# Order of the key and value chunks, place of x's last quarter, and buffers handed to the weight ring in an eight-core encoder block

## The diff under test

Keys and values: the order of the first eight chunks was k0 v0 k1 v1 k2 k3 v2 v3 and is now k0 v0 k1 v1 k2 v2 k3 v3 (the digit is the quarter of x). The last quarter of x is issued behind chunk index 10 instead of 12, and its high and low parts are made one chunk later. The transposes of the keys move from chunk 11 to 14, the sum of x's squares from chunk 6 to 7. The first bias row of the gates is fetched at 27 instead of 10, the second at 38 instead of 43, the GLU bias at 12 instead of 16, and GpSimd spreads them in the order of use. The ring gets the place of the first gate row as one more buffer (`LEFT_GATE_SLOT`), and it and the second gate row's place are released after six used chunks, one of the two high-part buffers after seven; all these waited for eight, or were not in the ring.

```diff
--- before.py
+++ after.py
@@ -72,7 +72,7 @@
 
 def plan_order():
 
-    order = [("k", 0, 0), ("v", 0, 0), ("k", 0, 1), ("v", 0, 1), ("k", 0, 2), ("k", 0, 3), ("v", 0, 2), ("v", 0, 3)]
+    order = [(kind, 0, q) for q in range(DQ) for kind in ("k", "v")]
     order += [("q", n, q) for n in range(2) for q in range(DQ)]
     order += [("glu", n, q) for n in range(DQ) for q in range(DQ)]
     order += [("gate", n, q) for n in range(N_GATE) for q in range(DQ)]
@@ -120,15 +120,15 @@
 N_COLS = _at
 
 
-XT_LOAD_AFTER = {1: 1, 7: 2, 12: 3}
+XT_LOAD_AFTER = {1: 1, 7: 2, 10: 3}
 LOC_LOAD_AFTER = 3
-KV_AT = (None, 1, 3, 4)
+KV_AT = (None, 1, 4, 5)
 LOC_AT = 2
 ROPE_GAIN_AT = 2
 K_AT = 8
 V_STORE_AT = 9
-TURN_K_AT = 11
-KT_STORE_AT = 12
+TURN_K_AT = 14
+KT_STORE_AT = 15
 
 GLU_SIGMOID_AT = (25, 33)
 GLU_PRODUCT_AT = (26, 34)
@@ -142,9 +142,9 @@
 QT_STORE_AT = 20
 Q_SCALE_AT = 21
 PARAMS_LOAD_AT = 1
-BGLU_LOAD_AT = 16
+BGLU_LOAD_AT = 12
 BQK_LOAD_AT = 4
-GATE_LOAD_AT = (10, 43)
+GATE_LOAD_AT = (27, 38)
 
 SCORES_AT = 22
 MAX_AT = SCORES_AT + 1
@@ -250,18 +250,19 @@
 def plan_slots():
 
     return ([(-1, N_CHUNKS)] * N_RING
-            + [(-1, 14), (-1, 15)]
+            + [(-1, 14), (-1, BGLU_LOAD_AT - 1)]
             + [(36, N_CHUNKS)]
             + [(19, 78)]
             + [(61, N_CHUNKS - 14)]
             + [(V_END - 1, N_CHUNKS)] * 2
-            + [(V_END - 1, 41)]
+            + [(V_END - 3, GATE_LOAD_AT[1] - 2)]
             + [(36, N_CHUNKS)]
             + [(42, N_CHUNKS)] * 2
             + [(OUT_C - 1, G_FIN_C - 1)]
-            + [(V_END - 1, N_CHUNKS)] * N_HIGH
+            + [(V_END - 2, N_CHUNKS), (V_END - 1, N_CHUNKS)]
             + [(V_END - 1, V_END - 1)]
-            + [(V_END - 2, TURN_C_AT[0] - 1)])
+            + [(V_END - 2, TURN_C_AT[0] - 1)]
+            + [(V_END - 3, GATE_LOAD_AT[0] - 2)])
 
 
 ATT_SLOT = N_RING
@@ -277,6 +278,7 @@
 HIGH_SLOT = K_SLOT + 1
 LAST_V_SLOT = HIGH_SLOT + N_HIGH
 SQUARES_SLOT = LAST_V_SLOT + 1
+LEFT_GATE_SLOT = SQUARES_SLOT + 1
 
 
 def plan_ring():
@@ -290,6 +292,8 @@
         slot = min((s for s in range(len(free_after)) if c <= last_chunk[s]), key=lambda s: free_after[s])
         if c == V_END - 1:
             slot = LAST_V_SLOT
+        if c == BGLU_LOAD_AT - 1:
+            slot = X_SLOT
         slots.append(slot)
         before.append(None if first[slot] else free_after[slot])
         first[slot] = False
@@ -303,6 +307,7 @@
 RING_SLOT, RING_BEFORE, RING_TURN = plan_ring()
 BIAS_FREE = max(c for c in range(MIX_C + 4 * DQ) if RING_SLOT[c] == BIAS_SLOT) + 1
 GATE_FREE = max(c for c in range(MIX_C) if RING_SLOT[c] == GATE_SLOT) + 1
+LEFT_GATE_FREE = max(c for c in range(MIX_C) if RING_SLOT[c] == LEFT_GATE_SLOT) + 1
 X_FREE = max(c for c in range(MIX_C) if RING_SLOT[c] == X_SLOT) + 1
 ATT_FREE = max(c for c in range(MIX_C) if RING_SLOT[c] == ATT_SLOT) + 1
 G_FIN_FREE = max(c for c in range(N_CHUNKS) if RING_SLOT[c] == K_SLOT) + 1
@@ -355,7 +360,7 @@
         r_gates = (r_kv, r_kv + 8 * KB)
         slot_at = ([r_ring + s * CHUNK * 4 for s in range(N_RING)] + [r_att, r_x, r_x, r_bias, r_cn]
                    + [r_kv_slot, r_kv_slot + 8 * KB, r_gates[1]] + [r_kt, r_v, r_att, r_k]
-                   + [r_high + s * CHUNK * 4 for s in range(N_HIGH)] + [r_v, r_cn])
+                   + [r_high + s * CHUNK * 4 for s in range(N_HIGH)] + [r_v, r_cn, r_gates[0]])
         w_raw = [at(f"w_raw{s}", [CHUNK], F32, o) for s, o in enumerate(slot_at)]
         w_low = [at(f"w_low{s}", [CHUNK], F32R, o) for s, o in enumerate(slot_at)]
         w_high = at("w_high", [N_HIGH, CHUNK], F32R, r_high)
@@ -614,7 +619,11 @@
                     sp.wait_ge(q_turned, 2)
                 elif s == NEAR_SLOT:
                     sp.wait_ge(c_ready, 2)
-                elif KV_SLOT <= s < KT_SLOT:
+                elif s in (GATE_SLOT, LEFT_GATE_SLOT):
+                    sp.wait_ge(chunk_used, V_END - 2)
+                elif s == HIGH_SLOT:
+                    sp.wait_ge(chunk_used, V_END - 1)
+                elif KV_SLOT <= s < GATE_SLOT:
                     sp.wait_ge(chunk_used, V_END)
                 elif s == KT_SLOT:
                     sp.wait_ge(scores_ready, HEADS)
@@ -733,16 +742,16 @@
                 pool.wait_ge(k_ms_ready, t + 1)
                 root(k_rstd[:, heads], k_ms[:, heads]).then_inc(k_rstd_ready, 1)
 
-            pool.wait_ge(bgate_loaded, 16)
-            pool.partition_broadcast(gates[0][0:LOC, :], gates[0][0:1, :], channels=LOC).then_inc(bgate_spread, 1)
             pool.wait_ge(q_ms_ready, 1)
             root(q_rstd[0:MIX, :], q_ms[0:MIX, :]).then_inc(q_rstd_ready, 1)
             pool.wait_ge(bglu_loaded, 16)
             pool.partition_broadcast(glu[0:LOC, :, :].rearrange("p two n -> p (two n)"),
                                      glu[0:1, :, :].rearrange("p two n -> p (two n)"),
                                      channels=LOC).then_inc(bglu_spread, 1)
-            pool.wait_ge(bgate_loaded, 16 * 2)
-            pool.partition_broadcast(gates[1][0:LOC, :], gates[1][0:1, :], channels=LOC).then_inc(bgate_spread, 1)
+            for w in range(2):
+                pool.wait_ge(bgate_loaded, 16 * (w + 1))
+                pool.partition_broadcast(gates[w][0:LOC, :], gates[w][0:1, :],
+                                         channels=LOC).then_inc(bgate_spread, 1)
 
 
             pool.wait_ge(var_copied, 1)
@@ -979,9 +988,7 @@
                     act.dma_start(b_qk[0:1, :], b_in[0:V_G * WIDE].partition_broadcast(1)).then_inc(bqk_loaded, 16)
                 if i in GATE_LOAD_AT:
                     w = GATE_LOAD_AT.index(i)
-                    act.wait_ge(chunk_used, C_OF["v", 0, 2] + 1)
-                    if w == 1:
-                        act.wait_ge(chunk_used, GATE_FREE)
+                    act.wait_ge(chunk_used, (LEFT_GATE_FREE, GATE_FREE)[w])
                     act.dma_start(gates[w][0:1, :], b_in[GATE_G * WIDE + D * w:GATE_G * WIDE + D * w + D]
                                   .partition_broadcast(1)).then_inc(bgate_loaded, 16)
                 if i == V_STORE_AT:
@@ -1461,7 +1468,7 @@
                         pe.matmul(ps, kv_high[half][:, kk, tok], wh, start=start, stop=False)
                         pe.matmul(ps, kv_high[half][:, kk, tok], wl, start=False, stop=False)
                         ins = pe.matmul(ps, kv_low[half][:, kk, tok], wh, start=False, stop=stop)
-                    if c == C_OF["v", 0, 2] and kk == 0:
+                    if c == V_END - 1 and kk == 0:
                         x_total()
                 ins.then_inc(chunk_used, 1)
```

## The computation

```python
h = rmsnorm(x, norm_mix_g)                      # x: 512 x 2048, f32
z = h @ w_in + b_in                             # 2048 -> 8192 columns
q, k, v, cv, gates = jnp.split(z, SPLITS, axis=-1)
q, k = rope(rmsnorm(q)), rope(rmsnorm(k))       # 8 query heads, 4 key/value heads of 128
a = block_attention(q, k, v) @ w_attn_o         # every query sees all 512 positions
c = conv_module(cv) @ w_conv_o                  # GLU, depthwise conv 31, layernorm, silu
x = x + (sigmoid(g_a) * a + sigmoid(g_c) * c) @ w_out
gt, val = jnp.split(rmsnorm(x, norm_ffn_g) @ w_ffn_up, 2, axis=-1)
x = x + (silu(dwconv3(gt)) * val) @ w_ffn_down  # 5632 hidden channels
y = rmsnorm(x, norm_final_g)
```

## Baseline

| | before |
|---|---|
| time, median of 3 runs | 768.37 us (766.97 to 769.3) |
| profiled execution, its own time | 775.98 us |
| its span, slowest core | 773.7 us |
| spans of the 8 cores | 757.7 to 773.7 us |
| TensorE matmul busy | 712.3 us (92%) |
| loaded and stored by DMA | 246.48 MB, mean 319 GB/s |
| weight and x queue | 93.8% of 16 engines |
| VectorE, ScalarE, GpSimd busy | 191.4, 156.6, 33.9 us |

### Profiler output for the unedited kernel

The page is one execution under the profiler, slowest core; times in us unless marked ns, Lnnn a source line. Parts: engine busy times, 40 slices in busy tenths (PEclk is TensorE's granted clock), DMA queues, the critical chain, the costliest instruction groups (busy, mean ns, idle before and its releaser), DMA issues.

```text
span 773.7 us, 9870 instructions; the slowest of 8 cores (757.7 to 773.7 us)
## 1 busy us (share of the span) xinstructions
PE 712.3 (92%) x4256; PEld 299.1 (39%) x4256; DVE 191.4 (25%) x372; ACT 156.6 (20%) x337; POOL 33.9 (4%) x35
## 2 busy tenths in 40 slices
PE   4996999989999999999999997888787899999996
PEld 3875873323333322222334342333232333332353
DVE  4654250236974212312111011010101010101011
ACT  5534161234520153212111001010101010101001
POOL 0310221010010000000000000000000000100000
PEclk9998999999999999999999999999999988888887
DMA  9999639999999999999999999999999999999993
GB/s 264 281 339 332 218 113 302 339 337 339 345 336 341 341 338 327 338 334 332 338 343 330 336 338 339 339 335 335 340 339 338 337 332 341 341 342 335 340 327 100
DMA packets 36189, 246.48 MB, mean 319 GB/s; under 512 B 4258, under 2 KB 5612, under 8 KB 6765
## 3 DMA queue, kind: packets, MB, share of 16 engines
q1 hardware_dynamic: 35008, 244.34, 93.8%
q10 hardware_dynamic: 1138, 1.51, 0.9%
HBM read 245.31 MB, written 0.52 MB: 318 GB/s over the span
## 4 chain that ended last, share of the span: by engine, by line
PE 54%; DMA 28%; issue 14%; DVE 2%; POOL 1%; ACT 1%; SPq 0%; POOLq 0%; DVEq 0%; ACTq 0%
PE bank L1426 27%; DMA w_raw<-w_up_dram 22%; PE bank L1437 8%; PE bank L1461 4%; PE bank L1462 3%; PE bank L1463 3%; DMA g_fin<-g_final_dram 3%; PE bank L1446 3%; PE bank L1683 2%; DMA kv_x<-xt_all_dram 2%; PE bank L1481 1%; DMA w_raw<-w_in_dram 1%; PE bank L1510 1%; PE bank L1529 1%; DVE kv_low L1124 0%
## 5 line engine op out<-in xcount | busy, mean ns | idle before, releaser
L1437 PE MATMUL bank<-w_raw,h_plain 128*66 128x512 f32 x352 | 167.1, 635 | 9.7 <-DMA w_raw<-w_up_dram 9.7
L1426 PE MATMUL bank<-w_raw,loc_xg 128*32 128x512 f32 (+1 forms) x1344 | 149.7, 599 | 2.7 <-DVE glu L1144 2.7
L1683 PE MATMUL bank<-w_raw,f_u 128*64 128x256 f32 x704 | 91.5, 410 | 20.4 <-DMA w_raw<-w_down_dram 20.4
L1437 PEld LDWEIGHTS bank<-w_raw,h_plain 128*66 128x66 f32 x352 | 50.2, 146 | 119.9 <-issue 118.2
L1446 PE MATMUL bank<-w_raw,h_plain 128*64 128x512 f32 x352 | 87.5, 638 | 3.6 <-DMA w_raw<-w_up_dram 3.5
L1426 PEld LDWEIGHTS bank<-w_raw,loc_xg 128*32 128x32 f32 (+1 forms) x1344 | 39.7, 104 | 98.5 <-issue 93.9
L1683 PEld LDWEIGHTS bank<-w_raw,f_u 128*64 128x64 f32 x704 | 51.7, 145 | 59.6 <-DMA w_raw<-w_down_dram 20.6
L1461 PE MATMUL bank<-w_high,kv_high 128*128 128x512 f32 x128 | 52.8, 412 | 18.4 <-DVE w_low L1117 10.0
L1365 DVE TENSOR_SCALAR f_sum<-f_near,par 128x64 f32<-128x64 f32 x44 | 10.8, 310 | 232.3 <-ACT f_near L1051 232.3
L1041 ACT ACTIVATE f_gate<-bank,gate_scale 66x512 f32<-66x512 f32 x11 | 7.5, 682 | 244.6 <-PE bank L1437 244.6
L1463 PE MATMUL bank<-w_high,kv_low 128*128 128x512 f32 x128 | 52.0, 406 | 0.0
(11 more groups left out here) (167 smaller groups left out, 459.3 us busy)
## 6 DMA issues: line engine op xcount, KB each, us to landing
w_raw<-w_up_dram SPq DMA_DIRECT2D x88, 1024.0 KB, 34.4
w_raw<-w_in_dram SPq DMA_DIRECT2D x63, 1024.0 KB, 17.8
w_raw<-w_down_dram SPq DMA_DIRECT2D x43, 1024.0 KB, 34.1
w_raw<-w_out_dram SPq DMA_DIRECT2D x16, 1024.0 KB, 32.4
w_raw<-w_attn_o_dram SPq DMA_DIRECT2D x8, 1024.0 KB, 22.5
w_raw<-w_conv_o_dram SPq DMA_DIRECT2D x8, 1024.0 KB, 24.0
kv_x<-xt_all_dram SPq DMA_DIRECT2D x3, 1024.0 KB, 15.3
kv_x<-xt_all_dram SPq DMA_DIRECT2D x2, 512.0 KB, 7.4
```

The source lines that it names most:

```text
L1426: ins = pe.matmul(bank[2 * home + g % 2][rows, :], tokens[:, k0 + kk, QUARTER * third:QUARTER * third + n], w_raw[RING_SLOT[c]][:, block_c ...
L1437: ins = pe.matmul(ps, tokens[:, k0 + kk, :], w_raw[RING_SLOT[c]][:, block_cols(kk)], start=first and kk == 0, stop=last and kk == KQ - 1)
L1683: ins = pe.matmul(bank[n][OWN * s:OWN * s + OWN, 0:SIDE_W], own[:, kk, :], w_raw[RING_SLOT[c]][:, a:a + SIDE_W], start=False, stop=last an ...
```

## Measured

Run time went down by 1.2%.

| | before | after |
|---|---|---|
| time, median | 768.05 us | 758.79 us |
| ratio, 95% interval | | 0.9877 [0.9858, 0.9895] |
| profiled execution, its own time | 775.98 us | 757.65 us |
| its span, slowest core | 773.7 us | 755.7 us |
| weight and x queue, share of 16 engines | 93.8% | 95.4% |

What follows compares the result with a forecast made beforehand. The prediction took the DMA engines as full from 120 us, so the end follows the bytes still to load and the loss lies before. Sum: 768.4 - 20.2 (hole) + 3 (taken back) = 751 us, range 745 to 760.

Steps and rivals of the forecast that it cites:

- The hole of 20.2 us at 80 to 120 us is filled: At 80 to 120 us, queued loads bridge the whole stretch of slow DMA; up to 20 us of DMA time comes back.
- The count behind it: From slot lists: six used chunks let loads run through chunk 22 (before 20), seven 24 (before 21), eight 28 (before 27).
- TensorE gets 8 us ahead: Before the split weights, the 5.9 us wait vanishes; 42 matmuls, 9.0 us, lost at 60 to 80 us; counted as 8 us.
- the low clock beside it: At 60 to 80 us, 51 matmuls at clock 0.76, against 93 in the next 20 us; claimed to vanish.
- The wait for the GLU bias vanishes: TensorE gains the 2.7 us wait for the GLU bias, now fetched four chunks earlier; part of some 12 us.
- 3 us come back as full buffers: DMA cannot outrun buffers PE frees: PE gains some 12 us, load landing must give 8 of 11.9; 3 us taken back.
- The rival: Keys ready one chunk later hold TensorE; buffers full at 160 to 230 us; 771 us; chance of slower 0.03.

## Review

### Why the direction and range were right and the size was not

**Main cause.** The kernel is 9.3 us faster (768.05 to 758.79 us) because the new order of the first eight chunks keeps TensorE from waiting for x's last quarter, which is wanted one chunk later. In the kernel before, the chain of core 7 ran from that quarter's load over the split of x and of the weights to TensorE (start, length, what):

```profile
56.51 12.26 DMA kv_x<-xt_all_dram
75.29 2.29 DVE w_low L1109
77.63 0.79 PE bank L1461
```

The wait was 5.0 to 8.0 us at its longest over the eight cores, and 60 to 80 us held 48 to 57 matmuls; after the change the wait is gone on every core and the stretch holds 90. TensorE then frees buffers 10 us earlier, and it is for buffers that the loads stand still at 80 to 120 us (DMA share 0.53 before, 1.00 after, means of the cores).

Three variants show it. With the new order, the new place of that load and the bias loads, but without the extra buffer and the early releases, the kernel took 758.13 us, against 757.43 us for the whole change and 766.66 us for the kernel before on the same chip. With that load put back to its old place as well, it took 764.45 us against 775.88 us for the kernel before on another chip, 0.9855 of it [0.9806, 0.9904]. The extra buffer, the bias loads and releases as early as the old order allows, in the old order, gave 766.97 us against 766.66 us. The turn of the keys moved with the order in all of them and was not timed apart.

**The account in DMA time.** The rest of the run is limited by bytes (share 1.00 from 260 to 720 us), so a microsecond in which the DMA engines are not idle counts once. Below is idle time saved (+) or added (-) against the kernel before, worked out as the share, averaged over the eight cores of each profile, times the length of the stretch.

| kernel | 40-60 | 80-120 | 150-200 | 200-260 | sum | timed gain |
|---|---|---|---|---|---|---|
| the whole change | -5.1 | +18.8 | -5.4 | +0.6 | 8.9 | 9.3 |
| new order, without the extra buffer and early releases | -4.7 | +14.7 | -1.3 | +0.8 | 9.5 | 8.5 |
| old order, with extra buffer and early releases | 0.0 | +4.8 | -5.1 | 0.0 | -0.3 | -0.3 |
| second row, x's last load as before | -0.1 | +11.1 | +0.3 | +0.8 | 12.1 | 11.4 |
| the whole change, GLU bias spread before the root of the query norms | -5.0 | +18.7 | +0.3 | +0.8 | 14.8 | 14.2 |

All times are us. The sums meet the timed gains within about 1 us. All rows are set against the one profile of the kernel before, while each timed gain is against that kernel on the same chip. What the early releases win at 80 to 120 us, some 4 to 5 us, they lose at 150 to 200 us, in either order. With the spread first they keep it (last row), so the releases may pay there; no run has the spread first without them.

**The steps of the forecast, 751 us in a range of 745 to 760.**

- *The hole of 20.2 us at 80 to 120 us is filled.* Right: the mean share went from 0.53 to 1.00, 18.8 us (from the rates that the forecast quotes, 164 and 168 against 338 GB/s, the hole would be 20.4 us). But the forecast gave this to the ring of buffers, and that is not the main cause: the new order without the ring's changes brings 14.7 us of it, and with them in the old order 4.8 us came. The count behind it was also off by one: in the kernel before, seven used chunks let the loads run through chunk 22 and not 21, since chunk 22 waits only for the sum of x's squares, which is taken in the seventh chunk.
- *TensorE gets 8 us ahead, since the wait for x's last quarter and the low clock beside it vanish.* Right in kind, a little too small. The first chunk behind the key and value chunks starts at 102.0 us instead of 112.4 us, medians of the eight cores: 10.4 us. In the old order with the ring's changes it starts at 110.9 us.
- *The wait for the GLU bias vanishes, since the bias is fetched four chunks earlier.* This step failed. The wait stayed at 2.0 to 6.3 us. On core 7 the row had landed by 120 us; its spread over the partitions waited for its turn in GpSimd's fixed order, behind the root of the query norms, and then 10.2 to 14.4 us more on the eight cores. The trace of the kernel before already had this, with 9.8 to 14.2 us; on its core 7:

```profile
145.03 1.69 POOL L708 TENSOR_TENSOR q_rstd<-q_ms,neg_half 66x8 f32<-66x8 f32 x1 [23.68 <-DVE q_ms L1134]
157.52 2.30 POOL L741 PARTITION_BROADCAST glu<-glu  x1 [10.80 <-issue]
```

With the spread put ahead of the root the wait went on all cores and the kernel took 752.44 us, 5.0 us less than the changed kernel beside it. The Trainium skill, "GPSIMD Engine Reference", section "2.1 Instruction dispatch", says that the first call of a freshly loaded routine costs about 6 us with no visible instruction. The trace shows such a gap between root and spread, but a longer one, and it is the first call of neither: on core 7 of the changed kernel a spread had run at 55.73 us and a root at 97.37 us. No run here shows what fills the gap.
- *3 us come back as full buffers, since TensorE frees them too slowly.* The place was right, the size and the reason were not: 5.4 us came back at 150 to 200 us, and with the spread first none did (+0.3 us). So the wait of the step above made this loss, and TensorE's pace without it would have been enough.
- *Left out of the sum:* the load of x's last quarter holds up the queue of loads until the fourth chunk is used, at 57 us, with two chunks fewer ahead of it. The DMA share of 40 to 60 us falls from 0.99 to a mean of 0.73, 5.1 us. With that load in its old place, and without the ring's changes, the share is 0.99 and TensorE still hardly waits (0.9 us on one core). But 3.6 us of the 4.6 us won there are idle again at 80 to 120 us, so what the place of this load costs in the end is less than the 5.1 us of its stretch; by the sums it is some 2.6 us, and the times do not show it beyond their intervals.
- *The rival, in which the keys' turn holds TensorE, buffers stay full and all is given back (771 us),* did not come: in the profile after, TensorE has no wait for keys between the start and 300 us.

The forecast missed by 7.8 us (751 against 758.8 us). The account gives 2.4 us of it to the full buffers (5.4 instead of 3), 5.1 us to the load that was not counted, and 1.4 us to the hole (18.8 instead of 20.2 us, where one core's value stood for all), less 0.6 us won at 200 to 260 us: 8.3 us. This says where DMA time is missing, not what each part would bring if it were mended. The range of 745 to 760 us held by 1.2 us, while the share of the ring, the GLU wait and the load of x were misjudged: that is in part luck.

### What to carry to other kernels

Where loads run as far ahead as buffers allow, an idle DMA is a symptom; ask first which engine frees the buffers, and what makes that engine late. Buffers released early move the idle time unless the consumer gets ahead too: check the next stretch in which all buffers are taken. And a load issued earlier helps only if its consumer's turn comes earlier; in a fixed order per engine, look at what stands in front of it.

### What was not expected of the hardware

On GpSimd a spread of a row over the partitions began 10.2 to 14.4 us after a power operation had ended (the root of the query norms), though on core 7 its input had been there for 25 us. The other way round, with 13.4 us between the two, the power operation (132.77 us) began as soon as its input was ready. On core 0 a wait of 6.26 us on TensorE ended at 152.32 us, and the mean granted clock of 150 to 160 us was 0.66, between the two levels of 1.2 and 2.4 GHz; the two together left 88 matmuls in 140 to 160 us, where the 20 us before had 188. The waits of 2.0 to 4.7 us on the other cores went with 0.83 to 1.00 in the same 10 us.
